# A decoder step on eight cores: sixteen warm-up products, the column sum of branch C one unit later, a square-root table asked for ahead twice, and the last scaling in three parts

**Profile.** The page is one execution under the profiler, slowest core; times in us unless marked ns, Lnnn a source line. Parts: engine busy times, 40 slices in busy tenths (PEclk is TensorE's granted clock), DMA queues, the critical chain, the costliest instruction groups (busy, mean ns, idle before and its releaser), DMA issues.

```text
span 434.6 us, 8826 instructions; the slowest of 8 cores (404.9 to 434.6 us)
## 1 busy us (share of the span) xinstructions
PE 416.6 (96%) x3250; PEld 413.7 (95%) x3250; DVE 144.7 (33%) x345; ACT 92.4 (21%) x215; POOL 63.9 (15%) x134
## 2 busy tenths in 40 slices
PE   6999996999999999999999999999999999999991
PEld 6999996999999999999999998999999999999991
DVE  3445999759102044122332224303311111010103
ACT  2121222262112166201001235321111111000001
POOL 0001786010000000022321000002122222000000
PEclk9999999788888888888888899999999999999997
DMA  7999999999574059737687479905999999970001
GB/s 209 329 342 325 344 336 339 342 339 298 188 235 152 2 174 326 275 104 254 223 279 253 181 225 296 336 17 189 267 328 341 333 342 339 321 265 3 0 2 51
DMA packets 16153, 103.28 MB, mean 238 GB/s; under 512 B 1872, under 2 KB 3280, under 8 KB 3952
## 3 DMA queue, kind: packets, MB, share of 16 engines
q1 hardware_dynamic: 15968, 102.72, 70.5%
q10 hardware_dynamic: 144, 0.00, 0.0%
HBM read 101.69 MB, written 1.03 MB: 236 GB/s over the span
## 4 chain that ended last, share of the span: by engine, by line
PE 87%; DVE 5%; issue 4%; DMA 1%; ACT 1%; DVEq 0%; ACTq 0%; SPq 0%
PE ps L437 49%; PE ps L690 14%; PE ps L581 8%; DVE conv L932 3%; PE ps L539 2%; PE ps L540 2%; PE ps L541 2%; PE ps L555 2%; PE ps L557 2%; PE ps L556 2%; DMA ring<-weights 1%; PE ps L593 1%; PE ps L656 1%; DVE big L905 1%; PE ps L621 1%
## 5 line engine op out<-in xcount | busy, mean ns | idle before, releaser
L437 PE MATMUL ps<-h,ring 128*128 128x136 f32 (+2 forms) x640 | 85.0, 299 | 0.8 <-DVE h L1056 0.8
L437 PEld LDWEIGHTS ps<-h,ring 128*128 128x128 f32 x640 | 84.1, 207 | 1.0 <-issue 1.0
L437 PE MATMUL ps<-h,extra 128*128 128x136 f32 (+1 forms) x384 | 51.2, 300 | 0.0
L437 PEld LDWEIGHTS ps<-h,extra 128*128 128x128 f32 x384 | 50.7, 209 | 0.1
L932 DVE SCALAR_TENSOR_TENSOR conv<-d_ext,cols_s,conv 128x166 f32<-128x166 f32 x120 | 44.8, 444 | 0.0
L690 PE MATMUL ps<-big,ring 128*128 128x136 f32 x320 | 37.4, 279 | 0.0
L690 PEld LDWEIGHTS ps<-big,ring 128*128 128x128 f32 x320 | 37.2, 190 | 0.0
L581 PE MATMUL ps<-branch,ring 128*128 128x136 f32 x256 | 35.9, 313 | 0.0
L581 PEld LDWEIGHTS ps<-branch,ring 128*128 128x128 f32 x256 | 35.8, 222 | 0.0
L437 PE MATMUL ps<-x_in,extra 128*128 128x136 f32 x256 | 30.1, 278 | 0.0
L437 PE MATMUL ps<-x_in,ring 128*128 128x136 f32 x256 | 30.0, 278 | 0.0
(11 more groups left out here) (175 smaller groups left out, 499.8 us busy)
## 6 DMA issues: line engine op xcount, KB each, us to landing
ring<-weights SPq DMA_DIRECT2D x65, 1024.0 KB, 9.2
extra<-weights SPq DMA_DIRECT2D x26, 1024.0 KB, 14.5
mats_s<-mats SPq DMA_DIRECT2D x1, 1150.0 KB, 31.4
big<-mem SPq DMA_DIRECT2D x1, 1024.0 KB, 19.2
k_cache_s<-k_cache SPq DMA_DIRECT2D x1, 1024.0 KB, 10.1
v_cache_s<-v_cache SPq DMA_DIRECT2D x1, 1024.0 KB, 13.3
x_in<-x SPq DMA_DIRECT2D x2, 332.0 KB, 5.4
y<-h SPq DMA_DIRECT2D x4, 136.0 KB, 2.2
```

Source lines behind the costliest of these rows:

```text
L437: ins = mm(bank((n, i))[:, 0:width], w[:, k, :], rhs(k), start=k == 0, stop=k == KT - 1)
```

**Timings so far.**

| what | value |
|---|---|
| time of the profiled execution | 436.14 us |
| its span on the slowest core (core 6) | 434.6 us |
| spans of the 8 cores | 404.9, 410.1, 431.5, 434.0, 432.3, 433.9, 434.6, 434.1 us |
| mean granted TensorE clock of the 8 cores | 0.991, 0.987, 0.922, 0.918, 0.914, 0.917, 0.916, 0.920 |
| busy on core 6 | PE 416.6 us (96%), DVE 144.7, ACT 92.4, POOL 63.9 |
| granted clock of core 6 in the stretch 88 to 246 us | 0.81 in each window (0.82 in that of 200 to 250 us) |
| the same in the windows 248:250 and 250:254 | 0.96, 1.00 |
| L932, one tap of the convolution, x120 | busy 44.8 us |
| TensorE's waits | 4.6 us (L442 for part_sum), 2.4 (first weights), 1.5 (ones), 0.8 (L437 for h of L1056), 0.7 (L605 for squares) |
| y stores | 4, of 136 KB, 2.2 us from issue to landing |

**Computes.**

```python
h = rmsnorm(x); z = h @ w_in                 # columns: branches A, B, C, D, and 4 gate blocks
a = pool_mix(...)                            # windows 2/4/8/16
b = b_b * dwconv3(b_c * b_h)
c = gelu(c_u) * (tril(W_s) @ layernorm(gelu(c_v)) + b_s)
d = silu(layernorm(dwconv31(d_a * sigmoid(d_b))))
x += sum_k(sigmoid(g_k) * (branch_k @ w_branch_k)) @ w_mix_out
x += cross_attend(rmsnorm(x), memory keys and values) @ w_xo
x += relu(rmsnorm(x) @ w1)**2 @ w2
y = rmsnorm(x)
```

**Modification.** The first column sum of branch C's layer norm stands behind the third `cu` unit in place of the second; VectorE runs 8 taps less ahead of its part of that sum, and 12 in place of 8 behind the next part. The later column sums of branches C and D move back by one to three gate units, and the low halves of the memory (`memory_rest`) are made behind C's gate. The warm-up has 16 products in place of 8. A one-element Sqrt stands ahead of the squares of x1 and of those of x3. The last scaling is split into tiles 0-1 and 2-4 (VectorE) and 5-7 (GpSimd), and ScalarE's queue stores the third part.

```diff
-WARM_UP = 8
-Y_PARTS = 4
+WARM_UP = 16
+Y_TILES = (0, 2, 5, 8)
@@ sync
-            for j in range(Y_PARTS):
-                sp.wait_ge(*((y_ready, j + 1) if j < Y_PARTS - 1 else (y_last, 1)))
+            for j in range(2):
+                sp.wait_ge(y_ready, j + 1)
                 sp.dma_start(y_d[:, y_part(j), :], h[:, y_part(j), 0:T]).then_inc(outs, 16)
-            sp.wait_ge(outs, 16 * (2 + Y_PARTS))
+            sp.wait_ge(outs, 16 * 5)
@@ tensor
             for c in range(CT):
                 unit("cu", c, tokens(HALO), T)
-                if c == 1:
+                if c == 2:
                     c_sum()
...
-            after_gate = {1: c_var, 6: c_turn, 9: c_mix, 19: d_mean, 26: d_variance}
+            after_gate = {4: c_var, 9: c_turn, 12: c_mix, 20: d_mean, 26: d_variance}
@@ scalar
-            after_gate = {2: c_root, 3: memory_hi, 7: c_turned, 22: d_square,
+            after_gate = {3: memory_hi, 5: c_root, 10: c_turned, 22: d_square,
...
             for m in range(V_EARLY):
                 panel_hi("v", m)
+            f(soft[:, 0, 0:1], eps[:, :], ACT.Sqrt)
             for m in range(KT):
                 square(("mix", m), x1, m, x1_sq)
             root(rstd[:, 0:T], AUX0[:, 0:T], D_MODEL, x1_sum, x1_std)
...
                 out(("f1", n), hidden[:, n, :], T, ACT.Relu)
+            f(soft[:, 0, 0:1], eps[:, :], ACT.Sqrt)
             for m in range(KT):
                 square(("f2", m), x3, m, x3_sq)
             root(rstd[:, 0:T], AUX1[:, 0:T], D_MODEL, x3_sum, x3_std)
+            act.wait_ge(y_last, 1)
+            act.dma_start(y_d[:, y_part(2), :], h[:, y_part(2), 0:T]).then_inc(outs, 16)
@@ vector
-            convolve(16)
+            convolve(8)
...
             feature_sum(part_sum[:, 0:T], ln_sq[:, :, :], cv_sq_part)
-            convolve(8)
+            convolve(12)
             dve.wait_ge(cv_std, 1)
...
-            convolve(8)
-            memory_rest()
             convolve(CT * 31 - taps[0])
...
             c_gate()
+            memory_rest()
             d_centre()
...
-            for j in range(Y_PARTS - 1):
-                v.tensor_tensor(h[:, y_part(j), 0:T], h[:, y_part(j), 0:T], over_tiles(rstd[:, 0:T], KT // Y_PARTS),
-                                ALU.mult).then_inc(y_ready, 1)
+            for j in range(2):
+                v.tensor_tensor(h[:, y_part(j), 0:T], h[:, y_part(j), 0:T],
+                                over_tiles(rstd[:, 0:T], Y_TILES[j + 1] - Y_TILES[j]), ALU.mult).then_inc(y_ready, 1)
@@ gpsimd
-            g_.tensor_tensor(h[:, y_part(Y_PARTS - 1), 0:T], h[:, y_part(Y_PARTS - 1), 0:T],
-                             rstd[:, 0:T].unsqueeze(1).broadcast_to([P, KT // Y_PARTS, T]), ALU.mult).then_inc(y_last, 1)
+            g_.tensor_tensor(h[:, y_part(2), 0:T], h[:, y_part(2), 0:T],
+                             rstd[:, 0:T].unsqueeze(1).broadcast_to([P, Y_TILES[3] - Y_TILES[2], T]),
+                             ALU.mult).then_inc(y_last, 1)
```

More of the change, by code:

```diff
@@ L343, in y_part @@
     def y_part(j):
-        return slice(j * KT // Y_PARTS, (j + 1) * KT // Y_PARTS)
+        return slice(Y_TILES[j], Y_TILES[j + 1])
     AUX0, AUX1 = PS[:, BANKS, :], PS[:, BANKS + 1, :]
```

**Effect.** The edit saved 7.9% of the run time.

The changed kernel takes 402.53 us (median of 4 runs, 402.27 to 474.19), the kernel before 436.86 us (4 runs, 436.75 to 437.09). The ratio is 0.9213, 95% interval 0.9192 to 0.9234; it leaves out the changed kernel's slow run of 474.19 us, in which four cores had a mean granted clock of 0.81 to 0.82. The profile of the kernel before (436.14 us) has, on six of its eight cores, a stretch of about 160 us at a granted clock of 0.81, and its four timed runs lie within 0.4 us of each other and near that profile. The other three runs of the changed kernel have a mean clock of 0.99 or more on every core. In later runs, in which the kernel before has no such stretch, it takes 412.8 us.

What follows compares the result with a forecast made beforehand. TensorE, busy for 96% of the span, was taken to bound the kernel. Savings of 2.5 + 7.0 + 1.3 + 0.8 + 1.0 = 12.6 us gave 424.2, set to 424.5 us for a little loss; range 418 to 430 us.

Steps and rivals of the forecast that it cites:

- I take that stretch to stay as long: Six cores at 0.81 of the clock from about 86 to 247 us; the stretch was taken to keep its length.
- the case in which it vanishes: The 0.81 stretch gone on all cores: time near 400 us, held for unlikely, no number for its chance.
- The warm-up: Start: twice the warm-up fills TensorE's 2.36 us pause, full clock from about the first weights on; 2.5 us saved.
- Branch C's sum: TensorE's 4.64 us wait and the slow clock after it both go: VectorE 3.0 us earlier, TensorE asks 1.9 later; 7.0 us.
- Table loads: The last load, 1.28 us, leaves the tail; the one for x1 saves TensorE's wait of 0.8 us.
- The stores: Tail: SyncE keeps two of three stores, the third on another queue; last issue about 1.0 us sooner.
- The strongest rival of the forecast: Without pauses the 0.81 stretch begins at 16 us, still ends at 247, costs 13.3 us: 437.8 us; slower by over 0.2%: 0.04.
- Per us of stretch the forecast took 0.19 us as lost: In the rival's longer stretch: 70 us more at the 0.81 clock, times 0.19, costs 13.3 us.

**Why the prediction was wrong.**

The prediction was 424.5 us, with a range of 418 to 430; measured were 402.5. The direction was right, the time was not.

**The main cause: the clock of the kernel before.** Of the 34.3 us between 436.9 and 402.5, 24 are a stretch of about 160 us at a granted clock of 0.81 that six of the eight cores of the kernel before had, and the changed kernel's three low runs did not. In later comparisons the kernel before ran without it and took 412.8 us (34 of 36 runs). The rows of its profile, first two of the slowest core, then one of core 1, which had no stretch (window and its length, busy us and number of instructions of TensorE's matmuls, its weight loads, VectorE, ScalarE and GpSimd, then the granted clock, the DMA share and GB/s):

```profile
88.00:240.00 152.00, 152.00 (x1100) 151.70 (x1099) 47.59 (x108) 37.22 (x71) 15.91 (x30) 0.81 0.66 222
...
248.00:254.00 6.00, 6.00 (x53) 6.00 (x53) 0.00 (x0) 1.34 (x8) 0.00 (x0) 0.99 0.30 93
...
100.00:240.00 140.00, 138.90 (x1177) 137.89 (x1179) 44.30 (x98) 38.13 (x83) 14.76 (x23) 1.00 0.74 249
```

The step that failed is "I take that stretch to stay as long": the forecast kept these 160 us at 0.81 in the changed kernel, which ran without them. The stretch was read as a property of the load, and the case in which it vanishes was put at near 400 us and called unlikely. The profile had a warning: cores 0 and 1 ran the same program in 404.9 and 410.1 us at a mean clock of 0.99, so the stretch was not in the work. Core 1, with a pause of 4.1 us and no stretch, is 24.5 us shorter than the slowest core and was the row to forecast from: 410.1 for the span, and 1.5 us more for the execution (436.1 against 434.6), is 411.6, about 1 us from the 412.8 that the kernel takes without the stretch. Whether the change itself kept the stretch away in that first comparison is not shown.

**The warm-up, 16 products in place of 8 (forecast: 2.5 us saved).** The full clock came with the first weights, as forecast, and the 32 first instructions cost less (5.2 us in place of 7.3). But the weights did not come sooner: TensorE then waited 0.78 and 0.76 us for the next ones, and the third unit began at 15.02 us in place of 15.22. The 16 products alone, in the kernel before, gave a ratio of 0.9995 (0.9983 to 1.0008) among runs without the stretch; in the changed kernel, 8 products took 403.0 and 403.7 us against 402.5 and 403.5 with 16. The forecast had counted TensorE's time and left out what its next units wait for.

What the forecast did not see at all is that these products can bring the stretch on: 28 of 36 later executions with 16 of them had a low clock, 3 of 56 with 8, and two pairs of kernels that differ in this constant alone agree in it. In one comparison the whole change took 428 us with 16 products (ratio to the kernel before 1.0365) and 403.0 us with 8 (ratio 0.9764). In the three traces of it with 16 the clock falls at 20 us and returns at about 180. Why the first comparison showed the reverse, the kernel before near 436.9 us in all four runs and no stretch of this kind in the four of the changed one (one, at 474.19 us, had four cores at 0.81 to 0.82 throughout), is open; there it began at about 86 us, a few us behind the return to the full clock after the pause. On that chip a part of the pause in it is therefore not excluded. The chip of that comparison may differ from the two used later; that was not tried.

The Trainium skill, page "TensorE: Matmul & The Clock Gate", section "Seeing it yourself", names a peak-current limit that takes TensorE's clock to 13/16. The level agrees, 13/16 being 0.8125 and the rows showing 0.81. The Trainium skill has it on the whole die and for as long as the load lasts; here, in a run with 16 products, cores 6 and 7 had it while 4 and 5 beside them, under the same load, ran at 0.99, and it ended after 160 us in the middle of dense work, so for this stretch the measurement decides against both. Four untraced runs of 474 to 477 us do look more like the Trainium skill's case: all four cores of one die, in one run all eight cores, had a mean clock of 0.81 to 0.87. That more cores reaching the full clock together at the start is what trips the limit would fit the longer warm-up; it is argued, not shown.

**Branch C's sum, asked for one unit later and made 8 taps earlier (forecast: 7.0 us).** Right in mechanism and nearly in size. The pause of 4.6 us shrank to 0.4 and the half clock behind it went; the new schedule alone gave 6.4 us (406.4 us against 412.8). With the pause put back into the changed kernel by 12 taps of VectorE, runs without the stretch rose from 402.5 to 409.7 and 410.7 us. With the pause of the kernel before filled by idle products instead, only 1.6 us were won, and the filling ended 0.6 us late on the slowest core: the half clock is the smaller part, the wait the larger.

**Table loads (forecast: 1.3 + 0.8 us).** Right: the Sqrt runs without a load ahead of it, the time from the last column sum to the end fell from 8.5 to 7.2 us, and the wait of 0.8 us for h, the input of the units behind the norm of x1, went (1.1 us on cores at the full clock). No run has the table loads alone; the change with 8 warm-up products is 2.6 to 3.4 us below the new schedule alone, which leaves room for these two (2.4 us) and little else.

**The stores, three on two queues in place of four on one (forecast: 1.0 us).** Missed. The last store is issued 0.7 us earlier against the reciprocal, but each lands 2.8 to 2.9 us after its issue in place of 2.2; from the reciprocal's start to the end it is 6.2 us, before 6.1. The forecast ended at the issue and took the landing to be fixed. Whether the size of the stores or the second queue makes them land later was not tried apart.

**The sum.** Without the stretch on either side the change is worth 412.8 - 402.5 = 10.3 us of the 12.6 forecast: 6.4 for the schedule, by the traces about 2.4 for the table loads, and 1.5 that no run here assigns. The strongest rival of the forecast, a stretch that begins at 16 us and still ends at 247 (437.8 us), did come true in kind in the later runs: it began at 20 us. It did not end at 247 us, though; it kept its 160 us, and cost 24.5 us in the changed kernel (428.0 against 403.5). Per us of stretch the forecast took 0.19 us as lost; the rows give 0.16, an instruction taking 138.4 ns in it and 116.0 behind it.

**What to carry to other kernels.**

Look at the granted clock core by core before forecasting: when some cores run the same program at 0.99 and others at 0.92, those at 0.92 do not measure the work, and the forecast should stand on those at 0.99, with the clock as a second case with a chance of its own. Move a wait by moving the work that it waits for, as the eight taps did; filling idle time with products saves only the half clock behind it, and a longer warm-up can cost far more than it gives, so time its length by itself and in many runs. For the tail, follow a store to its landing and not to its issue.

**What the runs showed of the hardware.**

- A stretch at a granted clock of 0.81 lasts about 160 us in each of the four traces that show it: from 20 to 180 us in three with 16 warm-up products, from 86 to 248 us in the first profile of the kernel before. It sets in on pairs of cores (0 and 1, 2 and 3, 4 and 5, 6 and 7; one pair or several) and costs about 24 us where it takes no pause away. A low clock came in 28 of 36 later runs with 16 warm-up products against 3 of 56 with 8. Four runs (474 to 477 us) show a mean clock of 0.81 to 0.87 on all four cores of a die, or on all eight.
- In the first profile of the kernel before, core 0 paused for 2.4 us and did the next 32 instructions in 3.89 us, at a clock of 1.00; core 4 paused for 2.5 us and took 5.54 us for them, with a window at 0.57 in it; core 1 paused for 4.1 us and took 6.30, with a window at 0.50. So the cores of one run differ in what the pause costs them.
- Cores at 0.81 with 16 warm-up products and the old schedule had no pause ahead of branch C's sum, since VectorE keeps up with the slower TensorE. So with 16 products alone the stretch cost 18 us when it came (430.6 against 412.6), and in the whole change 24.5 (428.0 against 403.5).
- Three stores on two queues (136 and 204 KB) landed 2.7 to 3.1 us after their issue in seven profiles, four of 136 KB on one queue 2.0 to 2.4 us in four.
